# Pairwise adds on GpSimd ahead of the first norm's sums, and the sums spread over three steps

**Trace summary.** The page is one execution under the profiler, slowest core; times in us unless marked ns, Lnnn a source line. Parts: engine busy times, 40 slices in busy tenths (PEclk is TensorE's granted clock), DMA queues, the critical chain, the costliest instruction groups (busy, mean ns, idle before and its releaser), DMA issues.

```text
span 1079.5 us, 15326 instructions; the slowest of 8 cores (1074.1 to 1079.5 us)
## 1 busy us (share of the span) xinstructions
PE 1064.0 (99%) x6040; PEld 892.1 (83%) x6040; DVE 670.5 (62%) x991; ACT 389.1 (36%) x607; POOL 260.6 (24%) x199
## 2 busy tenths in 40 slices
PE   8999999999999999999999999999999999999998
PEld 6688787888888888888888888778877679999998
DVE  5798537576675766687777777846774863232213
ACT  5643333433434243341344447422234454200002
POOL 0013232322324232005143345312131860000000
PEclk9999999999999999999999999999999899999999
DMA  9112321443354154895366542214666455888883
GB/s 261 65 40 78 117 78 56 159 137 113 104 174 135 44 174 137 277 316 167 103 209 213 155 163 83 81 59 125 201 204 181 143 151 175 268 282 286 272 274 122
DMA packets 70399, 172.14 MB, mean 159 GB/s; under 512 B 6836, under 2 KB 26364, under 8 KB 67428
## 3 DMA queue, kind: packets, MB, share of 16 engines
q1 hardware_dynamic: 69280, 168.54, 48.1%
q10 hardware_dynamic: 1048, 2.62, 0.8%
HBM read 141.79 MB, written 30.47 MB: 160 GB/s over the span
## 4 chain that ended last, share of the span: by engine, by line
PE 92%; DMA 4%; DVE 1%; POOL 1%; SPq 1%; issue 0%; ACT 0%; DVEq 0%; ACTq 0%
PE psum L623 64%; PE psum L823 15%; DMA up_raw<-ffn_units 3%; PE psum L947 2%; DMA added_a<-rel_rows 2%; PE psum L888 2%; PE psum L643 1%; PE psum L902 1%; PE psum L918 1%; PE psum L836 1%; PE psum L953 1%; PE psum L1008 1%; PE psum L795 1%; DVE up_lo L568 0%; SPq L2300 0%
## 5 line engine op out<-in xcount | busy, mean ns | idle before, releaser
L623 PE MATMUL psum<-h,up_hi 128*128 128x512 f32 x616 | 190.5, 389 | 1.5 <-DVE up_lo L1511 1.4
L623 PE MATMUL psum<-h,gate_hi 128*128 128x512 f32 x560 | 172.7, 390 | 1.2 <-DVE silu_gate L1637 1.2
L623 PE MATMUL psum<-operand,unit_hi 128*128 128x512 f32 x448 | 138.4, 390 | 0.3 <-DVE x L1740 0.3
L623 PEld LDWEIGHTS psum<-h,up_hi 128*128 128x128 f32 x616 | 115.5, 188 | 26.8 <-issue 2.3
L623 PEld LDWEIGHTS psum<-h,gate_hi 128*128 128x128 f32 x560 | 105.0, 188 | 23.8 <-DVE silu_gate L1637 2.0
L1740 DVE SCALAR_TENSOR_TENSOR x<-psum,x 128x512 f32<-128x512 f32 x144 | 97.6, 687 | 36.3 <-PE psum L623 25.7
L623 PE MATMUL psum<-h,up_lo 128*128 128x512 f32 x304 | 118.3, 389 | 0.0
L623 PE MATMUL psum<-h,gate_lo 128*128 128x512 f32 x280 | 108.9, 389 | 0.0
L623 PEld LDWEIGHTS psum<-operand,unit_hi 128*128 128x128 f32 x448 | 83.7, 188 | 18.8 <-issue 1.1
L623 PE MATMUL psum<-operand,unit_lo 128*128 128x512 f32 x224 | 87.2, 389 | 0.0
L823 PE MATMUL psum<-h_own,plain 128*128 128x136 f32 x608 | 75.3, 279 | 0.0
(11 more groups left out here) (283 smaller groups left out, 2113.0 us busy)
## 6 DMA issues: line engine op xcount, KB each, us to landing
plain<-plain_units SPq DMA_DIRECT2D x64, 512.0 KB, 5.2
w_raw<-plain_units SPq DMA_DIRECT2D x29, 512.0 KB, 4.9
operand<-hidden_parts SPq DMA_DIRECT2D x12, 1024.0 KB, 7.1
up_raw<-ffn_units SPq DMA_DIRECT2D x22, 512.0 KB, 4.6
gate_raw<-ffn_units SPq DMA_DIRECT2D x20, 512.0 KB, 4.7
hidden_differences<-t_rows SPq DMA_DIRECT2D x8, 1024.0 KB, 7.5
operand_raw<-hidden_differences SPq DMA_DIRECT2D x16, 512.0 KB, 5.7
unit_raw<-ffn_units SPq DMA_DIRECT2D x64, 128.0 KB, 4.0
```

The costliest lines, as they stand in the source:

```text
L623: mm = pe.matmul(out, w, m, start=first and n == 0, stop=last and n == 2, skip_group_check=onto)
```

**Starting point.**

| what | us |
| --- | --- |
| median of 3 runs | 1081.21 (1080.09 to 1081.22) |
| profiled execution | 1081.26 |
| its span, slowest core | 1079.5 |
| PE busy | 1064.0 (99%) |
| DVE busy | 670.5 (62%) |
| ACT busy | 389.1 (36%) |
| POOL busy | 260.6 (24%) |
| third square done, DVE starts `differences` | 30.6 |
| last matmul of the third group starts | 58.8 |
| `first_gates(0)`, start and duration | 53.81, 1.23 |

**Reference program.**

```python
def rms_norm(x, g):
    xf = x.astype(jnp.float32)
    y = xf * lax.rsqrt(jnp.mean(xf * xf, axis=-1, keepdims=True) + EPS)
    return (y * g.astype(jnp.float32)).astype(x.dtype)

def swiglu_ffn(x, g, w_in, w_out):
    h = rms_norm(x, g)
    gate, up = jnp.split(h @ w_in, 2, axis=-1)
    return (jax.nn.silu(gate) * up) @ w_out
...
x = x + 0.5 * swiglu_ffn(x, *ffn1)
```

**Change tried.** GpSimd adds the 16 squares in eight pairs, in place, each as its two squares are done. The PE sums eight blocks in place of sixteen: two after step 0 of the third group, two after step 1, four after step 2. ACT's last two squares wait for the pair whose slot they reuse. Later counts of the adds' semaphore are shifted by eight.

```diff
 SQUARE_RING = 14
+SQUARE_PAIRS = [(1, 2), (0, 3), (4, 5), (7, 8), (6, 9), (10, 11), (12, 13), (14, 15)]
+N_SUMMED = len(SQUARE_PAIRS)
+PAIRS_AFTER = [2, 2, 4]
...
-            def first_stats(p):
-                half, ring = SQUARE_ORDER[p] // KD, first_sq[p % SQUARE_RING]
-                if p == 1:
+            def first_stats(n):
+                place = SQUARE_PAIRS[n][1]
+                halves = [SQUARE_ORDER[p] // KD for _, p in SQUARE_PAIRS]
+                if n == 1:
                     pe.wait_ge(table_done, 1)
-                pe.wait_ge(square_done, p + 1)
-                first = p == [n // KD for n in SQUARE_ORDER].index(half)
-                last = all(n // KD != half for n in SQUARE_ORDER[p + 1:])
-                pe.matmul(psum[:, 6 + half, :], ones[:], ring, start=first, stop=last).then_inc(square_summed, 1)
+                pe.wait_ge(sumsq_done, n + 1)
+                mm = pe.matmul(psum[:, 6 + halves[n], :], ones[:], first_sq[place % SQUARE_RING],
+                               start=halves[n] not in halves[:n], stop=halves[n] not in halves[n + 1:])
+                mm.then_inc(square_summed, 1)
...
-                    if n == 2 and step == 0:
-                        for p in range(2 * KD):
-                            first_stats(p)
+                    if n == 2 and step < len(PAIRS_AFTER):
+                        for i in range(PAIRS_AFTER[step]):
+                            first_stats(sum(PAIRS_AFTER[:step]) + i)
...
                 if p >= SQUARE_RING:
-                    act.wait_ge(square_summed, p - SQUARE_RING + 1)
+                    act.wait_ge(sumsq_done, [i for i, pair in enumerate(SQUARE_PAIRS) if p - SQUARE_RING in pair][0] + 1)
...
             def first_roots(half):
-                act.wait_ge(square_summed, 2 * KD)
+                act.wait_ge(square_summed, N_SUMMED)
...
             def ffn1():
+                for p, place in SQUARE_PAIRS:
+                    pool.wait_ge(square_done, max(p, place) + 1)
+                    out = first_sq[place % SQUARE_RING]
+                    pool.tensor_tensor(out, first_sq[p % SQUARE_RING], out, ALU.add).then_inc(sumsq_done, 1)
                 pool.wait_ge(combined, 4)
```

More of the change, by code:

```diff
@@ L776, in token_stats @@
                 pe.wait_ge(root_done, NCH)
-                pe.wait_ge(sumsq_done, N_NORM)
+                pe.wait_ge(sumsq_done, N_SUMMED + N_NORM)
                 pe.matmul(psum[:, 6 + c, 0:CW], ones[:], sumsq[:, c, :], start=True, stop=True).then_inc(stat_full, 1)
@@ L1093, in norm_square @@
                 if n >= 3:
-                    act.wait_ge(sumsq_done, n - 2)
+                    act.wait_ge(sumsq_done, N_SUMMED + n - 2)
                 act.activation(square[:, n % 3, :], x[:, m, c0:c0 + w], ACT.Square).then_inc(square_done, 1)
@@ L2078, in norm_sums @@
                     else:
-                        pool.wait_ge(sumsq_done, n - 1)
+                        pool.wait_ge(sumsq_done, N_SUMMED + n - 1)
                         pool.tensor_tensor(sumsq[:, c, :], sumsq[:, c, :], square[:, n % 3, :], ALU.add).then_inc(sumsq_done, 1)
             def ffn1():
+                for p, place in SQUARE_PAIRS:
+                    pool.wait_ge(square_done, max(p, place) + 1)
+                    out = first_sq[place % SQUARE_RING]
+                    pool.tensor_tensor(out, first_sq[p % SQUARE_RING], out, ALU.add).then_inc(sumsq_done, 1)
                 pool.wait_ge(combined, 4)
```

**Estimate beforehand.** The PE, busy 99% of the span, was taken as the bound. Its win given back and 1 us more, plus 2.5 us at ACT's copy, made about +3.5 us, cut to +2.8 for partial collisions: 1084.0 us, range 1078.0 to 1088.0.

**Outcome.** Run time stayed within half a per cent, up by 0.44%.

The changed kernel took 1086.96 us (median of 10 runs; lowest 1085.02) against 1081.22 us for the kernel before. The ratio is 1.0044, 95% interval 1.0029 to 1.0059: slower by about 4.8 us. In some executions of every kernel the cores of one die show a lower clock and a time some per cent longer: ratios leave these out (but for one, told at its place), medians keep them, and the cores read in a profile are others.

A forecast was written before the change was run, and what follows sets the result against it.

The forecast's parts named there:

- The PE is owed 6.7 us: Third group on the PE: eight of the first norm's 16 sums go, 0.83 us each, 6.7 us in all.
- An add costs the DVE about 1 us, so the reciprocal starts near 55.5, 5.1 us late: DVE ahead of the reciprocal: eight adds make it 8 us slower, so it starts near 55.5 in place of 50.4.
- Eight adds end near 48: GpSimd, third group: adds of 2.16 us chained from 30.6 end near 48, so the PE could leave near 55.
- The fourth group starts at 60.1: Fourth group's start: its bank, freed by the first gates, comes at 60.1 against 59.1 before; the PE loses 1 us.
- The first copy out of PSUM by ACT (ScalarE) in the first hidden pair ends at 79.0: First hidden pair: the late DVE delays ACT's copy to 79.0; the PE arrives at 76.5 and loses another 2.5 us.
- Less some for adds that collide less than fully: Last step of the sum: some adds slow the DVE less than fully, so about +3.5 us becomes +2.8.
- Nothing beyond ACT's copy: First hidden pair: the forecast's sum ends at the PE's wait for ACT's copy, 2.5 us, with no later term.
- With free adds the kernel would win 4.3 us: If adds cost the DVE nothing: 2.7 us of its wait for the root plus 1.6 us of slack, about 4.3.
- The 1.6 us of slack seen at one semaphore: Kernel before, ACT's copy after the second gates: it ends at 73.86, the PE needs it at 75.48.
- the strongest way to the other side: Operations collide little with adds, DVE arrives at 47.7 to 48.5, kernel ends 3 to 4 us earlier; chance of faster 0.23.
- At half the collision it comes out even: Whole kernel: if the adds slow the DVE by half the full collision, the time equals that of the kernel before.

**Why the prediction was right or wrong.**

**The main cause, stated first.** Each GpSimd add that runs beside the work of the DVE (VectorE) costs the DVE 0.98 us. Eight of them stretch the DVE's work ahead of the first reciprocal from 17.07 to 24.87 us (7.8 us), of which 2.3 to 2.7 us were idle before; the rest, about 5 us, arrives at the PE (TensorE) through what the DVE frees and reads for it. The number that shows it: the kernel before, its 16 sums kept, with only the eight adds beside it, is slower by 0.44% (interval 0.28 to 0.60%), and the whole change by 0.44% (0.29 to 0.59%). The 6.7 us of matmuls that the change takes from the PE bought nothing. And with four adds in place of eight the DVE lost half as much, 3.9 us, and the ratio was 1.0009 (0.9992 to 1.0026).

**The forecast and its size.** 1084.0 us, 0.26% slower, was forecast; 0.44% slower was measured, about 4.8 us against 2.8. The direction and the cause, adds that slow the DVE, held; the path from the DVE to the PE's loss held in part. The terms, one by one (core 4, if no other is named):

- *The PE is owed 6.7 us.* Right: the third group, counted from its first sum, ended 6.4 us earlier.
- *An add costs the DVE about 1 us, so the reciprocal starts near 55.5, 5.1 us late.* Right: 0.98 us, and 55.30. The Trainium skill's page "SBUF — State Buffer", section "Who interferes with whom", says that a DVE instruction with two SBUF inputs contends with a GpSimd instruction that reads SBUF, through a port pair that one of them holds while the other stands. The trace agrees: eight adds, eight longer operations, six of which have two inputs in SBUF; the other two, `TENSOR_SCALAR` of one tensor, grew as much (0.48 to 1.52 us). It agrees with where this ends, too: the DVE's product of a PSUM and an SBUF tensor took 1.22 us at 88.23, its usual time, with a GpSimd operation beside it until 89.30.
- *Eight adds end near 48.* Wrong, without effect on the sum: they ended at 43.07. The forecast took 2.16 us an add from a place where the DVE's operations are twice as long; beside short ones an add took about 1.6 us. It let the PE leave the third group at 53.1, not 55, and so stand 7.05 us instead of 5.
- *The fourth group starts at 60.1.* Right: 60.11.
- *The first copy out of PSUM by ACT (ScalarE) in the first hidden pair ends at 79.0, where the PE arrives at 76.5: another 2.5 us.* The copy ended at 78.79. On six of the eight cores the PE didn't wait there (on the other two 0.80 and 0.39 us), since it had lost its time otherwise: in the wait of 7.05 us its clock fell to 1.2 GHz, stayed there until about 65.8 us, and the fourth group took 2.8 us longer. The forecast had no term for the clock; that 2.8 stands near its 2.5 is luck. Filling the wait with 7.0 us of matmuls that do nothing kept the clock up, brought a wait of 2.13 us for the copy, with a slow clock after it, and won nothing: the ratio to the kernel before was 1.0048 over six executions (1.0072, interval 1.0037 to 1.0106, with a seventh that took 1101.12 us). So the clock only decided in which form the DVE's delay was paid.
- *Less some for adds that collide less than fully, so +2.8 in place of +3.5.* This step was wrong: they collided in full, 7.8 us for eight. The discount was taken off against the rows.
- *Nothing beyond ACT's copy.* This is the term left out. The sum ended at the middle of the first hidden pair, but the PE needs the DVE once more in that pair, where the results are read and scaled: 1.33 us of wait in the changed kernel. From the start of the reciprocal to the second hidden pair six cores of the kernel before took 38.7 us without a wait; the median of the cores is 39.2 or 39.3 in the changed kernel and in each of four variants (the changed kernel without its adds, with the PE's wait filled or with four adds, and the kernel before with the adds beside it), whatever the PE did in between. The DVE sets this, since a core that kept its clock waited for that reading instead (1.67 us on core 1 with the adds alone). The DVE's own work from the reciprocal to that reading grew from 35.43 to 36.26 us, since GpSimd's later weight combinations now stand beside longer operations. The reciprocal 4.7 us later, 0.8 us more behind it, less 0.4 us that the PE had to spare there, is 5.1 us; the second hidden pair started 5.2 us later.
- *With free adds the kernel would win 4.3 us.* Wrong, by the same omission. Without any add, and half of the squares left out of the norm, it was 0.10% faster (interval 0.24% faster to 0.04% slower), about 1 us: waits of 2.15 us for ACT's copy and 1.62 us for the DVE's readings remained. The 1.6 us of slack seen at one semaphore was not the slack of the chain; the next place had 0.4 us, and on two cores of the kernel before the PE already waited 0.25 us there. So the strongest way to the other side, put at 3 to 4 us, was worth about 1.
- *At half the collision it comes out even.* The nearest case, four adds with twelve sums left on the PE, agrees: the ratio was 1.0009 (0.9992 to 1.0026), and the DVE's work grew by half as much, 3.9 us.

What stays open: on core 4 the second pair starts 1.3 us later with the adds alone, and 1.1 us later with the wait filled, than in the changed kernel. Over the cores the first difference is gone (medians 58.5 and 58.5 us from the first sum) and 0.5 us of the second is left, whose cause isn't shown. Nor is it shown where half of the 2.2 us goes by which the second pair starts earlier without any add, since the time fell by about 1 us only.

**What to carry to other kernels.**

An engine at 99% isn't the only limit where a second engine follows it closely in order: follow the second engine's queue to the place where it is idle again, and take the least slack on the way (here 0.4 us, behind one of 1.6), not the first one found. Work that is moved to GpSimd isn't free for the DVE when both read SBUF: here the price was 0.98 us an add, against 0.83 us of PE time that each add saved, and it fell on the engine that had no slack left. Run the moved work alone beside the old kernel; that one run gave the whole loss.

**What the runs showed of the hardware.**

The price of a collision depends on the number of GpSimd adds and hardly on the length of the DVE's operation. A 128x512 operation of 0.48 us became 1.52, one of 0.75 became 1.65 to 1.77, one of 0.68 became 1.77, and one of 128x1024 went from 1.23 to 2.20: 0.90 to 1.09 us more each time. The GpSimd add is longer too, by the more the longer its neighbour is: 1.29 us with no DVE operation beside it (at 103.53 us), about 1.6 beside short ones, 2.16 beside one of 2.20.

The PE's clock fell to 1.2 GHz in a wait of 7.05 us, and also after waits of 2.07 to 2.17 us. Of the same kernel some cores fell and some didn't: with only the eight adds beside the old kernel, 2.17 us on core 4 brought it down and 2.16 on core 1 left it at 2.4 GHz; without any add, 2.07 us on core 0 brought it down and 2.15 on core 4 didn't. The length of the wait alone doesn't tell these cases apart.

A slow clock cost nothing where the DVE was the limit. Without any add, core 4, whose clock stayed up, took 39.26 us from the reciprocal to the second hidden pair, and core 0, whose clock went to 0.50 of its full rate over 70 to 73 us, took 39.29.
